# ScalarE's function tables asked for by name ahead of the waits, in a two-layer hybrid decoder step

## The chip, the core and the metric

The kernel runs on one core of a Trainium2 chip. The metric is the device time of one execution in microseconds, the median of several runs. The engines of the core work side by side and meet only through semaphores: TensorE (matmuls, PE in the profile), VectorE (DVE), ScalarE (ACT), GpSimd (POOL) and SyncE (SP), which issues most of the transfers of weights.

## What is computed

One inference step of a trunk with two layers, for a prompt of 512 tokens and 8 sample tokens with states of their own, all in float32:

```python
def _trunk(x, states, params):
    for l in range(DEPTH):                       # 2
        h = _rmsnorm(x, g_mix[l])
        y, st = _mix(h, ...)                     # w_in, four mixers, w_out
        x = x + y
        h = _rmsnorm(x, g_ffn[l])
        if l % 2 == 0:
            x = x + _swiglu(h, ...)              # 1024 -> 2816 -> 1024
        else:
            x = x + _moe(h, ...)                 # top 2 of 8 experts, 1024 -> 1408 -> 1024
    return _rmsnorm(x, g_final), new_states
```

The four mixers are an mLSTM, a gated DeltaNet, a short gated convolution and a gated linear attention (GLA). ScalarE evaluates these of their functions: the root of the mean square as `exp(-0.5 ln(...))` in every norm, the l2 norms of the DeltaNet's queries and keys and the norms of the heads; exponentials of the decays and gates; `silu` behind the DeltaNet's convolution, for two output gates and in both feed-forward parts; `sigmoid` for the mLSTM's output gate; and the logarithms of the log-sigmoids and softplus. It also copies matmul results out of PSUM, and makes the high half of every weight.

## The kernel before

All 520 tokens are kept transposed, features on partitions (`X`, 8 tiles of 128 x 520). Every matmul against a weight is done on two halves of a number, high and low: ScalarE copies a raw weight tile into its high half (`split`, line 1120 and, for the experts, `split_turn`, line 1515), VectorE makes the low half as the difference, and TensorE multiplies high by high, high by low and low by high (`unit`, line 620). One such weight tile is a "unit": 31 of the input projection (`z`), 8 of the output projection (`o`), then those of the feed-forward part.

Nothing is scheduled by a planner. The list `ORDER` (line 361) is written out by hand, and each engine walks through it with functions of its own under the same names, so that `("z", 9)` followed by `"l2q"` means for TensorE and for ScalarE that their share of unit 9 stands ahead of their share of l2q in their queues. An engine carries its instructions out in the order in which they are written, and an instruction waits at its place for its semaphores. The part of the list that matters here:

```python
("z", 8), "tails", ("z", 9), "l2q", ("z", 10), "l2", "gtok", ("z", 11),
...
("gst", 3), "gout", ("hn", 0), "mbc", ("z", 17), "mtok", ("gate", 1), ("z", 18), "mst",
("z", 19), "mlog", ("z", 20), "mout", ... ("z", 23), ("hn", 1), ("z", 24), "lg", ...
("ylo", 0), "sc", ("hn", 2), ...
```

On ScalarE `z(l, u)` splits unit u + 2 and then copies the result of unit u out of PSUM. Nearly all its other instructions go through `ex` (line 1128), so that most rows of ScalarE bear that line. The steps that the change touches are these.

- `rn`: Squares of X, then, when TensorE has summed them over the partitions (`ssq_p`), Ln and Exp.
- `tails`: copies of the last inputs of the convolution, then three Silu. `l2q`: two Squares of queries and keys. `l2`: a Ln for each of the two sums that TensorE makes (`l2_p`), then two Exp.
- `hn(i)`, the norm of the heads of mixer i (0 DeltaNet, 1 mLSTM, 2 GLA): a Square of the output, once VectorE has put the sample tokens into it (`dec_v`), which releases TensorE's sums (`hn_p`), then Ln and Exp.
- `gate(i)`: the Sigmoid (1) or Silu (2) of an output gate. `mlog`: the exponentials of the mLSTM's weights, four heads of four instructions.
- `router`: a copy of the router's logits, Ln and Exp of the norm of each token, and the scaled rows, which go to memory and are gathered for each expert.
- `group`: the dense feed-forward part of layer 0, in a loop of one round and a second one written out. Ahead of it ScalarE waits for `stored_g`.
- the end: `turn` for each of eight experts (line 1532, one ahead of a loop), then the last norm, with five Squares, Ln and Exp (line 1559 on).

The program holds no loads of tables as written. [...]

Of the kernel before, what the change touches and what calls it, by code (L numbers as in the profile page):

```python
# [125 lines left out]
def build(nc, A, O):  # L126

    with ExitStack() as ctx:
# [985 lines left out]
        def _(act):  # L1114
# [11 lines left out]

            def ex(out, in_, func, name="a_ord", **kw):
                return inc(act.activation(out, in_, func, **kw), name)  # L1128
# [49 lines left out]
            def rn(l, n):  # L1178

                if n % 2 == 0:  # L1180
                    for k in range(KT):
                        sq(l, n, k)
                act.wait_ge(sem["ssq_p"], n + 1)
                ex(halves(RS), PS[:, 4:6, 0:HALF], ACT.Ln, scale=1.0 / D, bias=EPSC)
                own(act, "a_ord")
                ex(RS, RS, ACT.Exp, "rs_a", scale=-0.5)
                if n == 0:
                    split_at(0)
                    split_at(1)
                for k in range(KT):  # L1190
                    act.wait_ge(sem["h_f"], n * KT + k + 1)
                    if k == 0:
                        act.wait_ge(sem["unit_done"], UB[l] + (0 if n % 2 == 0 else ZU + OU))
                    ex(Hhi[:, k, :], TH[:, k % 2, :], ACT.Copy, "h_hi")
# [32 lines left out]
            def tails(l):  # L1227
# [8 lines left out]
                inc(last, "tail_a")  # L1236
                W(act, "conv_v", l)
# [3 lines left out]
                ex(GZ, GZ, ACT.Silu, "silu_a")  # L1241

# [63 lines left out]
            def hn(l, i):  # L1306
                o_, sq = ((OG, SQG), (OM, DA), (OL, SQL))[i]
                W(act, "dec_v", l, i + 1)
# [9 lines left out]
            def gate(l, i):  # L1318

                own(act, "z_evac")  # L1320
                if i == 1:
                    ex(GB[:, 6:8, :], GB[:, 6:8, :], ACT.Sigmoid, "gate_a")
                else:
                    ex(LA[:, 6:8, :], LA[:, 6:8, :], ACT.Silu, "gate_a")

# [106 lines left out]
            def router():  # L1432

                act.wait_ge(sem["rt_p"], 1)
# [19 lines left out]
            for l in range(LAYERS):  # L1454
# [20 lines left out]
                base = ZU + OU  # L1475
                act.wait_ge(sem["stored_g"], 1)
# [26 lines left out]


            router()
            base = UB[1] + ZU + OU

# [38 lines left out]

            act.wait_ge(sem["turns_v"], 1)
# [6 lines left out]
            rows_out(final)  # L1554
            for i in range(NT):
                act.wait_ge(sem["final_v"], NT + i + 1)
                inc(act.activation(R2[0:TT, i, :], XTK[0:TT, i, :], ACT.Square), "final_a")
# [865 lines left out]
```

## Time and profile before

| | us |
|---|---|
| median of 3 runs | 2294.12 |
| lowest and highest of them | 2293.06, 2294.44 |
| the profiled execution, its own time | 2296.81 |
| its span in the trace | 2295.1 |

| engine | busy us | share of the span |
|---|---|---|
| TensorE | 1952.7 | 85% |
| VectorE | 1187.7 | 52% |
| ScalarE | 866.0 | 38% |
| GpSimd | 213.8 | 9% |

Shares of busy time are averages over stages of a very different kind: in the dense part and in the experts TensorE works nearly without a break, while in the mixers it often waits for one or two instructions of another engine. Times in rows are in us from the start of the span. The mean granted clock of TensorE over the span was 0.9 of its full speed.

### The profile page before, as it was taken

To read this page: it belongs to the slowest core of one execution; us is meant where nothing else is said; L and a number is where in the kernel's file an instruction comes from. 1 tells how busy PE (TensorE), PEld (TensorE's weight loads), DVE (VectorE), ACT (ScalarE), POOL (GpSimd) and SP (SyncE) were. 2 spreads that over 40 slices of the span, in tenths; PEclk is the share of its full clock that TensorE was granted. 3 is DMA by queue.
4 is the path that set the end of the run, shared out by engine and by line. 5 is a ranking of instruction groups with operands and counts; after the bars stand their busy time and mean duration, and the time that the engine had idled before them with its cause. 6 is when DMAs were issued, how large, how long until landed. Compare 5 with 4: busy or idle time off the path is not lost.

```text
span 2295.1 us, 35257 instructions
## 1 busy us (share of the span) xinstructions
PE 1952.7 (85%) x14245; PEld 1840.8 (80%) x14245; DVE 1187.7 (52%) x1759; ACT 866.0 (38%) x1289; POOL 213.8 (9%) x240
## 2 busy tenths in 40 slices
PE   4888869886899999968797598868799999999993
PEld 4877748785799999968787487857799999999982
DVE  4643423445433233347334334544678887887773
ACT  5421123332422122244311132423455655565552
POOL 2011200003200000010012000030000000000011
PEclk9988878897899999989888778979899999999995
DMA  4200001111673233222100001113577867787773
GB/s 135 85 28 19 10 20 38 57 55 43 250 278 105 80 92 97 96 48 71 46 10 19 20 28 57 55 40 105 165 242 260 265 217 239 258 266 218 247 236 86
DMA packets 72304, 269.07 MB, mean 117 GB/s; under 512 B 13600, under 2 KB 14000, under 8 KB 70144
## 3 DMA queue, kind: packets, MB, share of 16 engines
q1 hardware_dynamic: 61216, 219.77, 30.2%
q0 software_dynamic: 10976, 47.68, 6.3%
q8 instruction: 86, 1.41, 0.2%
q14 instruction: 26, 0.21, 0.0%
HBM read 233.16 MB, written 34.25 MB: 117 GB/s over the span
## 4 chain that ended last, share of the span: by engine, by line
PE 71%; DVE 16%; ACT 7%; issue 4%; DMA 2%; POOL 0%; DVEq 0%; POOLq 0%; SPq 0%; ACTq 0%
PE ps L618 69%; DVE sb_w_lo L2193 3%; DVE sb_s L1585 3%; ACT sb_s L1128 2%; DVE sb_s L1593 2%; DVE sb_afg L2229 1%; ACT L1128 1%; DVE sb_y L1585 1%; ACT sb_w_hi L1120 1%; DVE sb_w_lo L1576 1%; PE ps L718 1%; DVE sb_h_lo L1585 1%; PE ps L1060 1%; DMA sb_w_raw<-in_wd 1%; ACT sb_y L1128 0%
## 5 line engine op out<-in xcount | busy, mean ns | idle before, releaser
L618 PE MATMUL ps<-sb_h_hi,sb_w_hi 128*128 128x260 f32 x1952 | 581.3, 298 | 45.2 <-DVE sb_h_lo L1585 28.3
L618 PE MATMUL ps<-sb_h_hi,sb_w_lo 128*128 128x260 f32 x1952 | 568.4, 291 | 0.0
L618 PE MATMUL ps<-sb_h_lo,sb_w_hi 128*128 128x260 f32 x1952 | 568.2, 291 | 0.0
L618 PEld LDWEIGHTS ps<-sb_h_hi,sb_w_hi 128*128 128x128 f32 x1952 | 387.2, 198 | 58.3 <-issue 43.3
L618 PE MATMUL ps<-sb_hg,sb_w_hi 128*128 128x320 f32 x1408 | 377.9, 353 | 15.4 <-DVE sb_w_lo L2193 8.6
L618 PEld LDWEIGHTS ps<-sb_h_lo,sb_w_hi 128*128 128x128 f32 x1952 | 386.9, 198 | 2.3 <-issue 2.1
L618 PEld LDWEIGHTS ps<-sb_h_hi,sb_w_lo 128*128 128x128 f32 x1952 | 385.9, 198 | 0.0
L1120 ACT ACTIVATE sb_w_hi<-sb_w_raw 128x1024 fp32r<-128x1024 f32 (+1 forms) x140 | 153.1, 1094 | 602.9 <-PE ps L618 602.9
L1576 DVE TENSOR_TENSOR sb_w_lo<-sb_w_raw,sb_w_hi 128x1024 fp32r<-128x1024 f32 (+1 forms) x140 | 177.6, 1270 | 388.6 <-ACT sb_w_hi L1120 388.5
L1515 ACT ACTIVATE sb_w_hi<-sb_w_raw 128x1024 fp32r<-128x1024 f32 (+1 forms) x241 | 276.1, 1146 | 250.1 <-PE ps L618 235.6
L618 PE MATMUL ps<-sb_hg,sb_w_lo 128*128 128x160 f32 x1408 | 331.5, 235 | 0.0
L2193 DVE TENSOR_TENSOR sb_w_lo<-sb_w_raw,sb_w_hi 128x1024 fp32r<-128x1024 f32 (+1 forms) x240 | 317.6, 1323 | 0.0
L618 PEld LDWEIGHTS ps<-sb_hg,sb_w_hi 128*128 128x128 f32 x1408 | 265.2, 188 | 27.9 <-DVE sb_w_lo L2193 24.3
L618 PEld LDWEIGHTS ps<-sb_hg,sb_w_lo 128*128 128x128 f32 x1408 | 270.0, 192 | 0.0
L618 PE MATMUL ps<-sb_s,sb_con 128*128 128x260 f32 (+6 forms) x288 | 117.3, 579 | 118.0 <-DVE sb_s L1585 79.3
L618 PE MATMUL ps<-sb_ag,sb_w_hi 128*128 128x320 f32 x704 | 187.9, 353 | 2.2 <-DVE sb_w_lo L2193 1.8
L618 PE MATMUL ps<-sb_s 128*128 128x128 f32 (+1 forms) x1240 | 165.7, 288 | 19.3 <-DVE sb_s L1585 13.9
L618 PEld LDWEIGHTS ps<-sb_s,sb_con 128*128 128x128 f32 (+1 forms) x288 | 59.5, 250 | 152.7 <-issue 59.4
L618 PEld LDWEIGHTS ps<-sb_s 128*128 128x128 f32 x1240 | 156.1, 202 | 26.1 <-DVE sb_s L1585 15.7
L618 PE MATMUL ps<-sb_ag,sb_w_lo 128*128 128x160 f32 x704 | 166.1, 236 | 0.0
L618 PEld LDWEIGHTS ps<-sb_ag,sb_w_hi 128*128 128x128 f32 x704 | 133.1, 189 | 6.2 <-issue 3.1
L618 PEld LDWEIGHTS ps<-sb_ag,sb_w_lo 128*128 128x128 f32 x704 | 135.4, 192 | 0.0
(261 smaller groups left out, 2422.7 us busy)
## 6 DMA issues: line engine op xcount, KB each, us to landing
sb_w_raw<-in_wgu SPq DMA_DIRECT2D x223, 512.0 KB, 4.0
sb_w_raw<-in_wd SPq DMA_DIRECT2D x80, 704.0 KB, 7.3
sb_w_raw<-in_wz SPq DMA_DIRECT2D x62, 512.0 KB, 3.5
rows_y<-sb_s POOLq DMA_DIRECT2D x16, 1280.0 KB, 27.8
sb_w_raw<-in_wo SPq DMA_DIRECT2D x16, 512.0 KB, 3.6
rows_y<-sb_x POOLq DMA_DIRECT2D x16, 320.0 KB, 5.5
sb_x<-in_xT SPq DMA_DIRECT2D x8, 260.0 KB, 5.4
rows_h<-sb_rows POOLq DMA_DIRECT2D x5, 416.0 KB, 4.9
```

Of the source, the lines that this page charges most:

```text
L618: return pe.matmul(out, lhsT, rhs, start=start, stop=stop, skip_group_check=True)
L718: last = pe.transpose(M[c][:, i * P:(i + 1) * P], src[:, c * C:(c + 1) * C], ident)
L1060: last = pe.transpose(PS[0:ST_, (6 if s == 0 else 4) + m // 4, (m % 4) * P:(m % 4) * P + P], YT[:, m, s * ST_:(s + 1) * ST_], ident)
L1120: inc(act.activation(Whi[:, s, 0:k * P], Wraw[:, raw, 0:k * P], ACT.Copy), "w_hi")
L1128: return inc(act.activation(out, in_, func, **kw), name)
L1515: inc(act.activation(split_e(i)[0][:, 0:n], raw[:, 0:n], ACT.Copy), "w_hi")
L1576: inc(dve.tensor_tensor(Wlo[:, s, 0:k * P], Wraw[:, raw, 0:k * P], Whi[:, s, 0:k * P].bitcast(F32), ALU.subtract), "w_lo")
L1585: return inc(dve.tensor_tensor(out, a, b, op), name)
L1593: return inc(dve.scalar_tensor_tensor(out=out, in0=a, scalar=s1, in1=b, op0=op, op1=op2), name)
L2193: inc(dve.tensor_tensor(lo[:, 0:n], raw_e(i)[1][:, 0:n], hi[:, 0:n].bitcast(F32), ALU.subtract), "w_lo")
L2229: inc(dve.tensor_reduce(out, PS[:, bank, 0:2 * CAP].rearrange("p (w n) -> p n w", w=2), AX.X, ALU.add), name)
```

## The change

A helper `table(name)` is added, which asks for a table by name where it stands, and ten calls of it. The build still puts in what is missing. Where a call asks for a table that is needed next anyway, the load that the build would have put in later falls away. No other instruction is moved, and the other engines' programs are the same.

```diff
--- before.py
+++ after.py
@@ -1124,6 +1124,12 @@
                     l = int(g >= UB[1])
                     split(g, kind_of(g - UB[l]), g % SPLIT, g % RAW, 16 * (g // RAW + 1))
 
+            EXP, LN, SILU, SIGMOID = "exp_and_others", "natural_log", "silu_and_others", "sigmoid_and_others"
+
+            def table(name):
+
+                act.preload_act_table_set(name)
+
             def ex(out, in_, func, name="a_ord", **kw):
                 return inc(act.activation(out, in_, func, **kw), name)
 
@@ -1180,6 +1186,7 @@
                 if n % 2 == 0:
                     for k in range(KT):
                         sq(l, n, k)
+                table(LN)
                 act.wait_ge(sem["ssq_p"], n + 1)
                 ex(halves(RS), PS[:, 4:6, 0:HALF], ACT.Ln, scale=1.0 / D, bias=EPSC)
                 own(act, "a_ord")
@@ -1234,11 +1241,13 @@
                                           CB[:, j, T + KCH - 1:CW - 1].rearrange("p (b w) -> p b w", w=KCH)[:, :, 1:4],
                                           ACT.Copy)
                 inc(last, "tail_a")
+                table(SILU)
                 W(act, "conv_v", l)
                 own(act, "tail_a")
                 ex(CB[:, :, 0:T], CY[:, :, 0:T], ACT.Silu, "silu_a")
                 ex(CB[:, :, T:TOK], CY[:, :, T + KCH - 1:CV:KCH], ACT.Silu, "silu_a")
                 ex(GZ, GZ, ACT.Silu, "silu_a")
+                table(LN)
 
             def l2q(l):
                 own(act, "silu_a")
@@ -1305,6 +1314,7 @@
 
             def hn(l, i):
                 o_, sq = ((OG, SQG), (OM, DA), (OL, SQL))[i]
+                table(LN)
                 W(act, "dec_v", l, i + 1)
                 if i != 1:
                     own(act, "o_a")
@@ -1317,11 +1327,13 @@
 
             def gate(l, i):
 
+                table(SIGMOID if i == 1 else SILU)
                 own(act, "z_evac")
                 if i == 1:
                     ex(GB[:, 6:8, :], GB[:, 6:8, :], ACT.Sigmoid, "gate_a")
                 else:
                     ex(LA[:, 6:8, :], LA[:, 6:8, :], ACT.Silu, "gate_a")
+                table(EXP)
 
             def mbc(l):
                 W(act, "hn_v", l, 3)
@@ -1431,6 +1443,7 @@
 
             def router():
 
+                table(LN)
                 act.wait_ge(sem["rt_p"], 1)
                 ex(halves(LGT), PS[0:8, 6:8, 0:HALF], ACT.Copy, "rexp_a")
                 act.wait_ge(sem["ssq_p"], 2 * LAYERS)
@@ -1473,6 +1486,7 @@
                 if l == 1:
                     break
                 base = ZU + OU
+                table(SILU)
                 act.wait_ge(sem["stored_g"], 1)
 
                 def group(e, last):
@@ -1544,6 +1558,7 @@
                         turned(it + 1)
                     split_turn(it, 2 * GF + m)
 
+            table(SILU)
             act.wait_ge(sem["turns_v"], 1)
             final = act.value_load(NI[0:1, 0:1], min_val=EXPERTS - 1, max_val=EXPERTS * ROUNDS - 1)
             split_turn(0, -1)
@@ -1552,6 +1567,7 @@
             with act.Fori(0, final) as before:
                 turn(before + 1, before)
             rows_out(final)
+            table(LN)
             for i in range(NT):
                 act.wait_ge(sem["final_v"], NT + i + 1)
                 inc(act.activation(R2[0:TT, i, :], XTK[0:TT, i, :], ACT.Square), "final_a")
```

The program of ScalarE goes from 48 loads to 47. At three places the rows of ScalarE's queue are shown, first as before, then as changed.

Behind `tails` of layer 0, up to the Ln of `l2` (`sb_w_hi` is a split, `sb_ga<-sb_s` the Silu of the convolution, `sb_s<-sb_ga` the two Squares, `sb_s<-ps,sb_con` the two Ln):

```order
L1128 ACTIVATE sb_ga<-sb_s 128x6x512 [waits conv_v]
L1128 ACTIVATE sb_ga<-sb_s 128x6x8
L1128 ACTIVATE sb_ga<-sb_ga 128x1040
L1120 ACTIVATE sb_w_hi<-sb_w_raw 128x1024 [waits unit_done,w_raw2]
L1128 ACTIVATE sb_gb<-ps 128x520 [waits rex_a,rows_v,unit_done]
L1128 ACTIVATE sb_s<-sb_ga 128x1040 [waits silu_a]
L1128 ACTIVATE sb_s<-sb_ga 128x1040
L1120 ACTIVATE sb_w_hi<-sb_w_raw 128x1024 [waits unit_done,w_raw0]
L1128 ACTIVATE sb_gb<-ps 128x520 [waits unit_done]
L1128 ACT_TABLE_LOAD
L1128 ACTIVATE sb_s<-ps,sb_con 128x1040 [waits l2_p] x2
L1128 ACT_TABLE_LOAD
```

```order
L1134 ACTIVATE sb_ga<-sb_s 128x6x512 [waits tail_a,conv_v]
L1134 ACTIVATE sb_ga<-sb_s 128x6x8
L1134 ACTIVATE sb_ga<-sb_ga 128x1040
L1131 ACT_TABLE_LOAD
L1120 ACTIVATE sb_w_hi<-sb_w_raw 128x1024 [waits unit_done,w_raw2]
L1134 ACTIVATE sb_gb<-ps 128x520 [waits rex_a,rows_v,unit_done]
L1134 ACTIVATE sb_s<-sb_ga 128x1040 [waits silu_a]
L1134 ACTIVATE sb_s<-sb_ga 128x1040
L1120 ACTIVATE sb_w_hi<-sb_w_raw 128x1024 [waits unit_done,w_raw0]
L1134 ACTIVATE sb_gb<-ps 128x520 [waits unit_done]
L1134 ACTIVATE sb_s<-ps,sb_con 128x1040 [waits l2_p] x2
L1134 ACT_TABLE_LOAD
```

The load ahead of the two Ln has gone up to behind the last Silu, ahead of a split, a copy out of PSUM and the two Squares.

The norm of the heads of the DeltaNet, `hn(0)` of layer 0 (`sb_s<-ps 128x512` are the two copies of the output out of PSUM, the first 128x1040 is the Square, the second the Ln, the third the Exp):

```order
L1128 ACTIVATE sb_s<-ps 128x512 [waits out_p] x2
L1128 ACTIVATE sb_s<-sb_s 128x1040 [waits o_a,dec_v]
L1128 ACT_TABLE_LOAD
L1128 ACTIVATE sb_s<-ps,sb_con 128x1040 [waits hn_p]
L1128 ACT_TABLE_LOAD
L1128 ACTIVATE sb_s<-sb_s 128x1040 [waits a_ord]
```

```order
L1134 ACTIVATE sb_s<-ps 128x512 [waits out_p] x2
L1131 ACT_TABLE_LOAD
L1134 ACTIVATE sb_s<-sb_s 128x1040 [waits o_a,dec_v]
L1134 ACTIVATE sb_s<-ps,sb_con 128x1040 [waits hn_p]
L1134 ACT_TABLE_LOAD
L1134 ACTIVATE sb_s<-sb_s 128x1040 [waits a_ord]
```

The load has gone from between Square and Ln to ahead of the Square. `hn(1)` and `hn(2)`, and the three of layer 1, have it in the same way.

The router (`sb_con<-ps` is the copy of the logits, the two `sb_rs_tok` are Ln and Exp):

```order
L1128 ACTIVATE sb_s<-sb_x 128x520 [waits ssum_v,wo_add]
L1128 ACTIVATE sb_con<-ps 8x520 [waits rt_p]
L1128 ACT_TABLE_LOAD
L1128 ACTIVATE sb_rs_tok<-ps,sb_con 104x5 [waits ssq_p]
L1128 ACT_TABLE_LOAD
L1128 ACTIVATE sb_rs_tok<-sb_rs_tok 104x5 [waits a_ord]
L1128 ACTIVATE sb_rows_1<-sb_x_tok,sb_rs_tok 104x1024 [waits rs_a,stored_g,xtk_v]
```

```order
L1134 ACTIVATE sb_s<-sb_x 128x520 [waits ssum_v,wo_add]
L1131 ACT_TABLE_LOAD
L1134 ACTIVATE sb_con<-ps 8x520 [waits rt_p]
L1134 ACTIVATE sb_rs_tok<-ps,sb_con 104x5 [waits ssq_p]
L1134 ACT_TABLE_LOAD
L1134 ACTIVATE sb_rs_tok<-sb_rs_tok 104x5 [waits a_ord]
L1134 ACTIVATE sb_rows_1<-sb_x_tok,sb_rs_tok 104x1024 [waits rs_a,stored_g,xtk_v]
```

The load ahead of the Ln has gone up to ahead of the copy.

## Rows read from the trace of the kernel before

**Rows 1.** The page's chain that ended last: share of the span by engine.

```profile
PE 71%; DVE 16%; ACT 7%; issue 4%; DMA 2%; POOL 0%; DVEq 0%; POOLq 0%; SPq 0%; ACTq 0%
```

**Rows 2.** Groups of ScalarE's instructions: busy us, mean ns, idle before, releaser.

```profile
L1128 ACT ACT_TABLE_LOAD x43 | 55.2, 1283 | 8.6 <-DMA sb_x<-in_xT 7.7
```

**Rows 3.** Timeline around l2, layer 0: start, us, engine, line, operation, idle before.

```profile
105.91 2.02 ACT L1128 ACTIVATE sb_s<-sb_ga 128x1040 f32<-128x1040 f32 x2
...
109.16 1.91 PE L618 MATMUL ps<-sb_s,sb_con 128*128 128x260 f32 x8
...
110.98 1.28 ACT L1128 ACT_TABLE_LOAD   x1
...
112.28 1.13 ACT L1128 ACTIVATE sb_s<-ps,sb_con 128x1040 f32<-128x1040 f32 x1
...
113.55 1.99 PE L618 MATMUL ps<-sb_s,sb_con 128*128 128x260 f32 x8 [2.48 <-ACT sb_s L1128]
```

**Rows 4.** Timeline around hn(0), layer 0.

```profile
327.60 0.60 ACT L1128 ACTIVATE sb_s<-ps 128x512 f32<-128x512 f32 x1 [2.08 <-PE ps L618]
328.29 1.07 ACT L1128 ACTIVATE sb_s<-sb_s 128x1040 f32<-128x1040 f32 x1
329.37 1.28 ACT L1128 ACT_TABLE_LOAD   x1
...
329.41 2.02 PE L618 MATMUL ps<-sb_s,sb_con 128*128 128x260 f32 x8 [1.85 <-ACT sb_s L1128]
331.47 1.13 ACT L1128 ACTIVATE sb_s<-ps,sb_con 128x1040 f32<-128x1040 f32 x1 [0.81 <-PE ps L618]
```

**Rows 5.** Timeline around hn(1), layer 0.

```profile
440.16 0.59 ACT L1128 ACTIVATE sb_ga<-ps 128x520 f32<-128x520 f32 x1
...
440.65 1.06 ACT L1128 ACTIVATE sb_y<-sb_s 128x1040 f32<-128x1040 f32 x1
...
441.76 2.02 PE L618 MATMUL ps<-sb_y,sb_con 128*128 128x260 f32 x8 [2.66 <-ACT sb_y L1128]
```

**Rows 6.** Timeline of ScalarE at hn(2), layer 0.

```profile
540.22 1.07 ACT L1128 ACTIVATE sb_s<-sb_s 128x1040 f32<-128x1040 f32 x1 [17.05 <-DVE sb_s L1850]
```

**Rows 7.** Timeline around the router's norm.

```profile
1596.88 1.07 PE L618 MATMUL ps<-sb_con,sb_s 128*104 128x1 f32 x10
1596.99 0.59 ACT L1128 ACTIVATE sb_con<-ps 8x520 f32<-8x520 f32 x1 [2.01 <-PE ps L618]
...
1598.89 0.27 ACT L1128 ACTIVATE sb_rs_tok<-ps,sb_con 104x5 f32<-104x5 f32 x1
```

**Rows 8.** Timeline at the first expert's first units.

```profile
1629.95 1.28 ACT L1128 ACT_TABLE_LOAD   x1
...
1630.87 0.49 DVE L2229 TENSOR_REDUCE sb_afg<-ps 128x160 f32<-128x320 f32 x1 [0.43 <-PE ps L618]
...
1631.49 1.04 ACT L1515 ACTIVATE sb_w_hi<-sb_w_raw 128x1024 fp32r<-128x1024 f32 x1
...
1633.20 0.42 PE L618 MATMUL ps<-sb_hg,sb_w_hi 128*128 128x320 f32 x1 [0.31 <-DVE sb_w_lo L2193]
```

**Rows 9.** Timeline at gate, mlog and the last norm; the chain's dense part.

```profile
362.25 1.06 ACT L1120 ACTIVATE sb_w_hi<-sb_w_raw 128x1024 fp32r<-128x1024 f32 x1 [2.20 <-PE ps L618]
...
376.42 1.28 ACT L1353 ACTIVATE sb_y<-sb_y,sb_s 128x128 f32<-128x128 f32 x4 [0.22 <-DVE sb_y L1585]
...
617.80 375.59 PE ps L618 x3132
...
2270.55 0.30 ACT L1559 ACTIVATE sb_rs_tok<-sb_ss_tok,sb_con 104x5 f32<-104x5 f32 x1 [3.28 <-DVE sb_ss_tok L2278]
```

**Rows 10.** Windows of TensorE: length, busy (matmuls), granted clock, DMA share, GB/s.

```profile
549.00:553.00 4.00, 0.00 (x1) 1.00 0.00 0
553.30:556.70 3.40, 3.40 (x18) 0.51 0.00 0
556.80:560.20 3.40, 3.40 (x30) 1.00 0.00 0
```

## The prediction, made before the changed kernel was run

> **What bounds the kernel now.** I read the chain that ended last first. TensorE holds 71% of it and ScalarE 7% [rows 1], so a table load can only matter where it lies on one of the short stretches in which TensorE waits for ScalarE. Next I read the groups of ScalarE's instructions: the loads, 43 in the largest group, 48 in all with the groups of two, one, one and one that are not shown, take 1283 ns each, and the engine is idle before the 43 for only 8.6 us together, 7.7 of it the start of the program [rows 2]. That is the first thing to see: in the kernel before, a load does not wait for what its ACTIVATE waits for. It starts when the instruction ahead of it is done, and the wait stands on the ACTIVATE behind it. Then I read the timeline around every load, for two questions: what follows it on ScalarE, and what TensorE does meanwhile.
>
> The order of the two kernels' instructions on ScalarE answers how much is moved. 33 of the 48 loads stand at the same place. Of the other 15, six go ahead of the Square in hn, two from the Ln of l2 up to the end of tails, two from the exponentials of mlog up to the Sigmoid, one ahead of the first copy of router, one from the first Silu of the experts up to the wait for the number of turns, one ahead of the last five Squares, and two at the entry of the dense part become one. So the sum has few terms. I work them out in layer 0; the same rows stand some 983 us later for layer 1.
>
> **l2, once a layer: a gain of 1.17 us.** Before, ScalarE finishes z(10), loads at 110.98 and starts the first Ln at 112.28 without idling, while TensorE's sums of squares began at 109.16 and took 1.91, so ended at 111.07 [rows 3]. TensorE then sits idle for 2.48 until that Ln is through. With the load done earlier the Ln can start at 111.07 plus the 0.04 that such a handover takes (331.47 against 329.41 + 2.02 in [rows 4]), at 111.11. Gain: 112.28 - 111.11 = 1.17. The moved load is put ahead of the split of z(11), the evacuation of z(9) and the two Squares, which end up 1.28 later. The first Square ended near 106.97 (half of the pair at 105.91 that took 2.02) and would end at 108.25; TensorE asks for it at 109.16, when z(10) is done, so 0.9 of cover is left. The second ends at 109.2, before ScalarE's next split can start. The cover is thin: if it failed the price would be what is left of 1.28. Behind it late next is TensorE's own work, the second sums. Bounds 0 and 1.28; I take 1.17.
>
> **hn(0), once a layer: a loss of 1.22 us.** Here the move goes the wrong way. Before, the order was copy, Square, load, Ln. The Square starts at 328.29, right behind the copies of the output, and the load at 329.37 runs while TensorE, released by the Square, does its sums from 329.41 to 331.43; even then ScalarE is idle for 0.81 before the Ln at 331.47 [rows 4]. So the old load is fully under TensorE's 2.02. In the changed kernel it stands ahead of the Square, and nothing gives it cover: the operand of the Square (dec_v) is long there, since ScalarE does not idle for it. Load 328.22 to 329.50, Square at 329.51 instead of 328.29: +1.22. TensorE's sums, the Ln, the exponential and the pair of broadcasts behind follow one on another and all move by it. Bounds 0 (if the load were absorbed) and 1.28.
>
> **hn(1), once a layer: a loss of 1.41 us.** The same pattern, with one difference. The Square at 440.65 starts before the evacuation of z(23) has ended (440.16 + 0.59 = 440.75), and TensorE, idle for 2.66, waits for it at 441.76 [rows 5]. With the load between them: 440.77 to 442.05, Square at 442.06 instead of 440.65, which is +1.41. z(24) is queued on TensorE behind these sums, so everything there moves too. Bounds 0 and 1.41.
>
> **hn(2): nothing.** The engine idles before that Square for 17 us in each layer, for the decode step of VectorE [rows 6], and the load would sit in that hole; before, it was under TensorE's sums.
>
> **router: a gain of 0.90 us.** Copy at 1596.99, then the load, Ln at 1598.89; TensorE's sums for the Ln began at 1596.88 and took 1.07, so they were ready at 1597.95 [rows 7]. ScalarE was idle for 2.01 before the copy, which covers the load in its new place. The Ln can start at 1597.99: gain 0.90, and all of the reciprocal root, the scaled rows and the gather hang on it. Bounds 0 and 1.28.
>
> **Experts: a gain of 0.31 us.** The load at 1629.95 stands ahead of the first Silu and the next split, which starts at 1631.49 [rows 8]. Without it the split is next held by the end of TensorE's second unit, which VectorE sees at 1630.87, so it starts 0.62 earlier. TensorE however waited only 0.31 for that split's second half, at 1633.20, and is bound by itself from there. In its new place the load lies in ScalarE's wait for the number of turns. Bounds 0 and 0.62.
>
> **The rest: nothing.** The Exp table asked for behind the Sigmoid fits into the 2.20 of idling before the split at 362.25, and the load it replaces was hidden, since the exponential at 376.42 had still 0.22 to wait for VectorE [rows 9]. In the dense part one load goes, but TensorE runs there from 617.80 for 375.59 without a break on the chain [rows 9], so it is not waiting for ScalarE. The last Ln idles 3.28 behind its load already [rows 9]. All the loads between a Ln and the Exp that follows it stay, each in the open.
>
> **Sum.** 2 x (1.22 + 1.41 - 1.17) - 0.90 - 0.31 = 2.92 - 1.21 = +1.71 us. The profiled execution took 2296.81 us with a span of 2295.1; it should become 2298.5 with a span of 2296.8. It lies 2.7 above the median of the runs, 2294.12, which becomes **2295.8 us**. A measurement of this kernel can tell about 0.2% (4.6 us) from no change, so this is no change that can be seen, the other way than the change is named for.
>
> The price of a load is read where nothing else holds back the next instruction: from 110.98 to 112.28, its 1.28 and 0.02 between [rows 3]. [...]
>
> **Rivals.**
>
> The clock. After a pause of TensorE, its granted clock is sometimes low for a while. [...] Chance of three or four: 12 in 100.
>
> The loads of hn cost nothing, because something that the rows do not show lets the Square start as before. Then only the gains are left: 2294.12 - 2.34 - 1.21 = 2290.6. Against it: loads and ACTIVATEs never overlap in any row that I read. 10 in 100.
>
> The gains, and the clock with them. [...] 4 in 100.
>
> The change does not do what it says: the places of the loads on the chip have no effect, since they ran ahead of their waits before. 2294.1, 6 in 100.
>
> A load moved ahead of an ACTIVATE costs more than its own 1.28, because the engine has to be empty around it. If it were twice the row, the four places in hn would add 4 x 1.28 = 5.1: 2300.9. Against it is the 0.02 of [rows 3]. [...] 2 in 100.
>
> **How the numbers follow.** The forecast, with up to two low stretches on top, has 66 in 100. Slower by over 0.2% (above 2298.7) are the clock at three or four places and the dearer load, 12 + 2 = 14. Faster by over 0.2% (below 2289.5) is the case of 2287.9 with 4, and 2 of the 10 of its neighbour. That leaves 80 for no change. The range goes from 2290.5, the gains without the losses, to 2300.0, three low stretches on the forecast (2295.8 + 4.1). It leaves out the 4 below and most of the 14 above.
>
> **What the profile of the changed kernel would show.** 47 loads instead of 48. The first Ln of l2 in each layer about 0.04 behind the end of TensorE's sums, with a pause of TensorE of 1.3 instead of 2.48. In hn(0) and hn(1) a load between the last evacuation or copy and the Square, TensorE's pause before the sums longer by 1.2 and 1.4, and ScalarE idle for about 2.1 between Square and Ln instead of 0.81. In router the Ln about 1.0 behind the copy. From 0 to 110 us the two traces should agree. The start of the dense part should lie +1.5 against before, the end of layer 1's mixers +2.9, the experts +1.7. I would be wrong if the Square of hn started as soon behind the copies as before, if l2's Ln still started 1.2 after the sums, or if TensorE's matmuls of z(24) ran at the low clock.

## The result

The changed kernel took **2307.36 us** (median of 5 runs, 2305.71 to 2308.69), the kernel before 2294.12 beside it. The ratio is 1.0051, with a 95% interval from 1.0032 to 1.0069, so the change makes the kernel slower by 7 to 16 us. The forecast was 2295.8 with a range up to 2300.0: wrong, and outside its range. The profiled execution took 2308.18 us with a span of 2306.5, 11.4 us above the one of before, at a mean granted clock of 0.899.

The rows of the changed kernel that answer to those of before follow in the same order. The chain's shares by engine, for [rows 1]:

```profile
PE 70%; DVE 16%; ACT 6%; issue 4%; DMA 2%; POOL 0%; DVEq 0%; POOLq 0%; SPq 0%; ACTq 0%
```

ScalarE's share fell and the kernel got slower. The groups of table loads, for [rows 2], are now split by the line that asks for them (L1131 is the new call by name). There are 47, of 1283 ns as before:

```profile
L1131 ACT ACT_TABLE_LOAD x25 | 32.1, 1283 | 0.4
L1134 ACT ACT_TABLE_LOAD x21 | 26.9, 1283 | 8.7 <-DMA sb_x<-in_xT 8.3
...
L1577 ACT ACT_TABLE_LOAD x1 | 1.3, 1283 | 0.0
```

In the trace of before, 46 of the 48 loads stand ahead of an Exp, Ln, Silu or Sigmoid that is another function than the last of these four. The other two stand ahead of the first Square (7.74) and of a split at the entry of the dense part (619.68).

Timeline around l2, layer 0, for [rows 3]:

```profile
104.76 1.28 ACT L1131 ACT_TABLE_LOAD   x1
...
107.51 2.02 ACT L1134 ACTIVATE sb_s<-sb_ga 128x1040 f32<-128x1040 f32 x2
...
109.39 1.91 PE L618 MATMUL ps<-sb_s,sb_con 128*128 128x260 f32 x8
...
111.34 1.13 ACT L1134 ACTIVATE sb_s<-ps,sb_con 128x1040 f32<-128x1040 f32 x1
...
112.61 1.99 PE L618 MATMUL ps<-sb_s,sb_con 128*128 128x260 f32 x8 [1.31 <-ACT sb_s L1134]
```

The load is gone from between the sums and the Ln. The sums end at 109.39 + 1.91 = 111.30 and the Ln starts 0.04 later; TensorE's pause is 1.31 instead of 2.48. The gain of 1.17 is there.

Timeline around hn(0), for [rows 4], and around hn(1), for [rows 5], both in layer 0:

```profile
324.23 0.60 ACT L1134 ACTIVATE sb_s<-ps 128x512 f32<-128x512 f32 x1 [2.08 <-PE ps L618]
324.85 1.28 ACT L1131 ACT_TABLE_LOAD   x1
326.14 1.07 ACT L1134 ACTIVATE sb_s<-sb_s 128x1040 f32<-128x1040 f32 x1
...
327.26 3.18 PE L618 MATMUL ps<-sb_s,sb_con 128*128 128x260 f32 x8 [3.07 <-ACT sb_s L1134]
...
330.48 1.13 ACT L1134 ACTIVATE sb_s<-ps,sb_con 128x1040 f32<-128x1040 f32 x1 [3.27 <-PE ps L618]
```

```profile
437.61 0.58 ACT L1134 ACTIVATE sb_ga<-ps 128x520 f32<-128x520 f32 x1
438.21 1.28 ACT L1131 ACT_TABLE_LOAD   x1
439.51 1.07 ACT L1134 ACTIVATE sb_y<-sb_s 128x1040 f32<-128x1040 f32 x1
...
440.63 3.68 PE L618 MATMUL ps<-sb_y,sb_con 128*128 128x260 f32 x8 [4.08 <-ACT sb_y L1134]
```

Read the brackets first: the pauses grew from 1.85 to 3.07 and from 2.66 to 4.08, by the 1.22 and 1.42 of the forecast. Then read the duration ahead of them: the same eight matmuls take 3.18 and 3.68 instead of 2.02, at a granted clock of 0.61 and 0.54 instead of 1.00 (windows of just these stretches). That was not in the sum. In hn(0) ScalarE then idles 3.27 for them, not 2.1.

Timeline at the router's norm, for [rows 7]: the Ln is 1.00 behind the copy, where it was 1.90.

```profile
1608.86 1.28 ACT L1131 ACT_TABLE_LOAD   x1
1610.85 0.59 ACT L1134 ACTIVATE sb_con<-ps 8x520 f32<-8x520 f32 x1 [0.71 <-PE ps L618]
1611.85 0.27 ACT L1134 ACTIVATE sb_rs_tok<-ps,sb_con 104x5 f32<-104x5 f32 x1 [0.41 <-PE ps L618]
```

TensorE's pause of 0.31 at the first expert (1633.20 before) is gone too. So every wait came out as worked out, and the total is off by ten. Following the start times of equal rows down the two chains shows where (us, difference is changed less before):

| place | before | changed | difference |
|---|---|---|---|
| second sums of l2, layer 0 | 113.55 | 112.61 | -0.94 |
| outputs ahead of hn(0) | 319.48 | 316.27 | -3.21 |
| pair of broadcasts behind hn(0) | 335.03 | 334.04 | -0.99 |
| head sums of hn(1) | 441.76 | 440.63 | -1.13 |
| VectorE behind z(24) | 459.52 | 460.05 | +0.53 |
| last ACTIVATE ahead of llog | 483.20 | 484.65 | +1.45 |
| behind llog | 498.24 | 504.96 | **+6.72** |
| dense part | 617.80 | 624.73 | +6.93 |
| layer 1, head sums of hn(0) | 1312.45 | 1317.02 | +4.57 |
| layer 1, last ACTIVATE ahead of llog | 1466.25 | 1474.56 | +8.31 |
| layer 1, behind llog | 1481.28 | 1494.91 | **+13.63** |
| router's rows | 1600.79 | 1613.75 | +12.96 |
| last experts' rows stored | 2240.50 | 2251.78 | +11.28 |

Not every entry of this table belongs to the change: an experiment below shows the same instructions 5 to 6 us apart at hn(0) from one execution to another. The two large steps are at llog, the small matmuls that form the gated attention's scores (64 records a layer, two for each of the 32 instructions), which the change does not touch. TensorE's groups, shapes apart (busy us, mean ns, idle before), first of the kernel before, then of the changed one; the first line is llog in both layers, the second the head sums of hn(1):

```profile
L618 PE MATMUL ps<-sb_s 128*128 128x64 f32 x128 | 14.7, 276 | 4.3 <-DVE sb_s L1585 4.3
...
L618 PE MATMUL ps<-sb_y,sb_con 128*128 128x260 f32 x16 | 4.0, 395 | 5.3 <-ACT sb_y L1128 5.3
```

```profile
L618 PE MATMUL ps<-sb_s 128*128 128x64 f32 x128 | 25.3, 394 | 3.6 <-DVE sb_s L1601 3.6
...
L618 PE MATMUL ps<-sb_y,sb_con 128*128 128x260 f32 x16 | 7.3, 640 | 8.2 <-ACT sb_y L1134 8.2
```

The windows of llog say that this is TensorE's clock, granted at 1.00 of its full speed or at 0.56 over the group; columns as in [rows 10], before, then changed:

```profile
486.70:488.90 2.20, 0.04 (x1) 0.00 (x0) 2.20 (x4) 1.97 (x4) 0.00 (x0) 1.00 0.00 0
488.90:496.30 7.40, 7.36 (x64) 7.22 (x64) 4.31 (x5) 0.00 (x0) 0.00 (x0) 1.00 0.46 142
```

```profile
488.50:490.30 1.80, 0.09 (x1) 0.00 (x0) 1.80 (x3) 1.74 (x3) 0.00 (x0) 1.00 0.00 0
490.30:503.00 12.70, 12.63 (x64) 12.44 (x64) 4.36 (x6) 0.00 (x0) 0.00 (x0) 0.56 0.26 83
```

The pause ahead is shorter in the changed kernel (1.80 for 2.20), the units ahead of it ran at full clock in both (1.00 from 475.00 on), and still llog is granted 1.00 in one and 0.56 in the other.

### The profile page after: what moved, and what is told of

The parts are those of the page before. It is cut to its first block, busy times and chain, and to the rows that moved or that the text cites. A ratio compares the mean times of both kernels' runs of the same rounds, so it can differ in the third digit from the quotient of the medians.

```text
span 2306.5 us, 35256 instructions
## 1 busy us (share of the span) xinstructions
PE 1960.3 (85%) x14245; PEld 1847.6 (80%) x14245; DVE 1187.6 (51%) x1759; ACT 865.0 (38%) x1288; POOL 213.8 (9%) x240
## 3 DMA queue, kind: packets, MB, share of 16 engines
q8 instruction: 86, 1.41, 0.2%
## 4 chain that ended last, share of the span: by engine, by line
PE 70%; DVE 16%; ACT 6%; issue 4%; DMA 2%; POOL 0%; DVEq 0%; POOLq 0%; SPq 0%; ACTq 0%
PE ps L618 68%; DVE sb_w_lo L2209 3%; DVE sb_s L1601 3%; DVE sb_s L1609 2%; ACT sb_s L1134 2%; DVE sb_afg L2245 1%; DVE sb_y L1601 1%; ACT sb_w_hi L1120 1%; DVE sb_w_lo L1592 1%; DMA sb_w_raw<-in_wd 1%; ACT L1134 1%; DVE sb_h_lo L1601 1%; PE ps L1060 1%; PE ps L718 1%; ACT sb_y L1134 0%
## 5 line engine op out<-in xcount | busy, mean ns | idle before, releaser
L618 PE MATMUL ps<-sb_s 128*128 128x128 f32 (+1 forms) x1240 | 179.0, 303 | 18.1 <-DVE sb_s L1601 12.7
L618 PEld LDWEIGHTS ps<-sb_s 128*128 128x128 f32 x1240 | 169.4, 217 | 24.7 <-DVE sb_s L1601 14.5
L1134 ACT ACTIVATE sb_s<-ps 128x512 f32<-128x512 f32 (+6 forms) x120 | 55.7, 498 | 216.8 <-PE ps L618 195.6
```

Of the source, the lines that this page charges most:

```text
L618: return pe.matmul(out, lhsT, rhs, start=start, stop=stop, skip_group_check=True)
```

## The experiments

Each kernel was run beside the kernel before on the same chip; the chips differ between the groups of runs, so kernels are compared by their ratios. Differences in us are made from the ratio, times 2294. Each kernel has one trace, of one execution; the time is of four to twelve runs. In the first group parts of the change are done or undone, and work is shifted.

**Only the loads of hn.** The kernel before with this one addition:

```
             def hn(l, i):
                 o_, sq = ((OG, SQG), (OM, DA), (OL, SQL))[i]
+                table(LN)
                 W(act, "dec_v", l, i + 1)
```

> The kernel before with one part of the change alone: a load of the Ln table asked for ahead of the Square in all six hn. Theory A (waits alone): four of the six loads lie in the open, 2 x (1.22 + 1.41) = +5.3 us, 2299.4. Theory B (clock): the same 5.3 us, and on top the small matmuls of llog behind them at the low clock in each layer, as in the changed kernel (5.3 us a layer there), since everything behind hn now starts at other moments: up to +16 us, 2310. Which of the two it is shows in the 64 matmuls of llog: 7.4 us in all at the high clock, 12.6 at the low.

Measured: 2314.9 us, ratio 1.0091 [1.0075, 1.0108], +21 us. The sums at hn(0) took 3.0, those at hn(1) 3.6, and llog took 12.7 in both layers. The harm of the change is in these moves.

**Everything but the loads of hn.** The changed kernel without that line:

> The changed kernel without the load ahead of the Square in hn (so the build puts it between Square and Ln as before); all other nine calls stay. Theory A: only the gains are left, 2.34 + 0.90 + 0.31 = 3.5 us, 2290.6. Theory B: the gains in waits are the same, but work behind l2 is moved by 1.2 us against before too, so that a stretch at the low clock may come or go at other places: between 2286 and 2302, and llog at 7.4 or 12.6 us whatever the waits.

Measured: 2287.0 us, ratio 0.9973 [0.9962, 0.9984], -6 us (3.7 to 8.7), where the waits of this half of the change give 3.55 (2 x 1.17 + 0.90 + 0.31). llog and the sums are at full clock (granted 1.00), 14.7 and 4.0 us for both layers, as before. The two halves add up to +15, the whole change measured +12.

**Two Squares at the start.** The kernel before with all work 1.2 us later (the result is overwritten):

```
             def rn(l, n):
+                if n == 0:
+                    act.wait_ge(sem["load_x0"], 8 * KT)
+                    for _ in range(2):
+                        ex(squares(n)[:, 0, :], X[:, 0, :], ACT.Square)
+                        own(act, "a_ord")
```

> The kernel before with two Squares more (their result is thrown away) ahead of the first one, so that all the rest is the same work, later by about 1.3 us. Theory A: +1.3 us and nothing else, 2295.4, llog at 7.4 us in both layers. Theory B: the low stretches lie differently against the work, so the time moves by more or less than 1.3 us, by up to 10 us either way, and with it how long llog takes.

Measured: 2297.7 us, ratio 1.0017 [1.0001, 1.0034], but the ten runs go from 2292.3 to 2308.1. In the profiled one llog is slow in layer 0 and not in layer 1, with the same pause right ahead (timeline of TensorE):

```profile
485.85 13.92 PE L618 MATMUL ps<-sb_s 128*128 128x64 f32 x64 [2.17 <-DVE sb_s L1590]
...
1476.14 7.36 PE L618 MATMUL ps<-sb_s 128*128 128x64 f32 x64 [2.17 <-DVE sb_s L1590]
```

So llog can fall to the low clock (0.50 over these 13.92 us, 1.00 over the 7.36) with no load moved at all. The two layers were not alike before it, though: in layer 0 the sums at hn(0) and hn(1) took 2.81 and 2.51 us, in layer 1 2.02 both times, behind the same pauses of 1.85 and 2.66.

**The load of hn(0) alone, of hn(1) alone.** As the first kernel, with `if i == 0:` or `if i == 1:` ahead of the call.

> The kernel before, and of the whole change only the load ahead of hn(0)'s Squares, in both layers. The pause ahead of the head sums grows by 1.2 us and the sums take 3.1 us in place of 2.0, so 2.3 us a layer: 2298.8 us if nothing else moves. Theory A (llog falls to the low clock because of the long pause and slow sums at hn(1), 46 us ahead of it): llog stays at 7.4 us in both layers, 2299 us. Theory C (llog falls whenever the work ahead of it ends a microsecond or two later or earlier than in the kernel before, whatever caused it, as the two extra Squares at the start did): llog takes over 10 us in at least one layer, 2304 to 2310 us.

Measured: 2313.5 us, ratio 1.0062 [1.0041, 1.0084], +14. llog took 13.92 us in both layers, at a granted clock of 0.50:

```profile
489.57 13.92 PE L618 MATMUL ps<-sb_s 128*128 128x64 f32 x64 [2.17 <-DVE sb_s L1593]
...
1482.84 13.92 PE L618 MATMUL ps<-sb_s 128*128 128x64 f32 x64 [2.17 <-DVE sb_s L1593]
```

> The kernel before, and of the whole change only the load ahead of hn(1)'s Squares, in both layers. The pause ahead of the head sums grows by 1.4 us and the sums take 3.7 us in place of 2.0: 3.1 us a layer, 2300.3 us if nothing else moves. Theory A: llog takes 12.6 us in both layers as in the changed kernel, 2310.8 us. Theory C: llog takes over 10 us in one layer or both, as it happens to fall, 2305 to 2311 us; then the same is to be seen with hn(0) alone.

Measured: 2314.5 us, ratio 1.0075 [1.0056, 1.0094], +17. llog took 12.6 us in layer 0 and 13.9 in layer 1, the sums of hn(1) 6.6 for both layers. The loads of one norm, one a layer, cost +14 and +17 where all six cost +21; the intervals overlap. That the long pause at hn(1) is needed for the low clock at llog fell with hn(0): there hn(1)'s pause is as before (5.3 us for both layers) and llog is at its slowest. The slow sums at hn(1), the other half of theory A, were there (5.1 us for both layers instead of 4.0), so this kernel alone does not clear them. In each of these traces the edit goes with a slow llog, as theory C has it.

The trace of hn(1)'s load shows one thing more. Up to hn(1) of layer 0 this kernel's instructions are those of the kernel before, and yet its head sums of hn(0) stand 6.28 us earlier than in [rows 4] and take longer behind the same pause:

```profile
323.13 2.81 PE L618 MATMUL ps<-sb_s,sb_con 128*128 128x260 f32 x8 [1.85 <-ACT sb_s L1134]
```

The kernel before with all dummies (below) likewise has the outputs ahead of hn(0) at 314.00 instead of 319.48, before its first dummy. Differences of this size ahead of hn(0) are therefore from one execution to another, and a trace that differs there from the one before says nothing of the edit.

**The changed kernel, shifted.** Four Squares at its start instead of none.

> The changed kernel with four extra Squares of 128x520 at the very start of ScalarE's work (their result is overwritten), which put all that follows 2.5 us later and alter nothing else. Theory A: llog stays at 12.6 us in both layers and the head sums at 3.2 and 3.7, 2310 us. Theory C: the clock stretches fall elsewhere: llog is back at 7.4 us in one layer or both, 2299 to 2305 us, or at other places the clock is lower.

Measured: 2314.7 us, ratio 1.0074 [1.0057, 1.0092]. llog stays slow in both layers (25.3 us) and the sums at 3.0 to 3.2 and 3.7. So a shift does not bring the clock back as it took it, which theory C would have it do. Of the kernels in which nothing is added ahead of llog, the kernel before and the one without hn's loads have it fast in both layers, the one with two Squares in one, and the other seven in neither. Among the traces taken the full clock at llog is the exception, and that of the kernel before is one.

In the second group TensorE's pauses are filled with dummy matmuls that nobody reads, and nothing else changes (`ltok` is a group of small matmuls of the gated attention, some 20 us ahead of llog and behind a pause of 4.97):

```
+            def fill(l, u, n):
+                if n:
+                    W(pe, "z_evac", l, u - 1)
+                for _ in range(n):
+                    mm(PS[:, 2 * (u % 2), 384:512], ident, ones)
...
             def hn(l, i):
+                fill(l, (17, 24, 29)[i], (10, 16, 0)[i])
                 W(pe, "hsq_a", l, i + 1)
...
             def ltok(l):
+                fill(l, 27, 20)
                 W(pe, "lke_v", l)
...
             def llog(l):
+                fill(l, 29, 7)
                 W(pe, "ki_v", l)
```

**Changed kernel, dummies ahead of the head sums.**

> The changed kernel, and on TensorE's queue, ahead of the wait for the head sums, 10 dummy matmuls (128x128 with 128 columns, read by nobody) at hn(0) and 16 at hn(1), in both layers. They lie in the pauses of 3.06 and 4.08 us that the moved load left, and take an estimated 2.1 and 3.4 us. Theory A (TensorE's clock falls behind a pause because the engine did nothing in it, and that is what the change pays): the head sums take 2.0 us again in place of 3.19 and 3.68, and with the earlier end of the low stretch the 64 small matmuls of llog may also come back to 7.4 us from 12.6; 1.2 + 1.7 a layer gives 2301.6 us without llog, 2291 with it. Theory B (the clock is low at fixed moments of the run, whatever TensorE does there): the sums stay at 3.2 and 3.7 us, the whole at 2307 us or up to 2 us above it.

Measured: 2306.5 us, ratio 1.0045 [1.0028, 1.0061]. The sums are back at 2.02. Timeline of TensorE at hn(1), the first row with its 16 dummies (x32, two records each), the second the sums:

```profile
432.85 3.73 PE L618 MATMUL ps<-sb_con 128*128 128x128 f32 x32
...
437.09 2.02 PE L618 MATMUL ps<-sb_y,sb_con 128*128 128x260 f32 x8 [0.51 <-ACT sb_y L1142]
```

llog took 26.8 us for both layers, so curing the sums does not cure it. Of the 5.5 us that the sums gave back the ratio shows 1.4 and the median 0.9: the profiled run is 5.8 ahead of the changed kernel's at the router and 2.7 at the end of the experts, and llog cost 1.5 more.

**Changed kernel, dummies ahead of ltok and llog.**

> The changed kernel, and on TensorE's queue 20 dummy matmuls ahead of ltok's wait (the pause of 4.97 us at 463.6) and 7 ahead of llog's wait (the pause of 1.8 us at 488.5), in both layers; the head sums are as in the change. Theory A (what TensorE did in the pauses just ahead decides its clock): llog's 64 matmuls take 7.4 us in place of 12.6, ltok's 32 matmuls behind the long pause are also shorter by an estimated 2 us, and the whole comes to 2307.4 - 10.6 - 4 = 2293 us, with the head sums still at 3.2 and 3.7. Theory B: llog stays at 12.6 us, the whole at 2307 us.

Measured: 2295.4 us, ratio 0.9994 [0.9981, 1.0006]. llog took 14.6 us for both layers, at a granted clock of 1.00.

**Changed kernel, only the 7 dummies ahead of llog.**

> The changed kernel with only the 7 dummy matmuls in the 1.8 us pause right ahead of llog, without the 20 ahead of ltok. If the short pause right ahead of llog is what lets the clock fall: llog 7.4 us in both layers, ltok's 32 matmuls still some 5 us, 2297 us. If it is the long pause of 4.97 us ahead of ltok, 20 us earlier: llog stays at 12.6 us and the whole at 2307 us.

Measured: 2298.5 us, ratio 1.0 [0.9986, 1.0013], from 1.0051. Seven matmuls of no use, in a pause of 1.8 us, take back 12 us by the ratios. That is as much as the change had cost, but the kernel before gains 6 us from the same dummies (below); with them in both kernels the change still costs 5.7 us (1.0000 against 0.9975, about 5 on either side). Timeline of TensorE, dummies and llog:

```profile
489.18 1.83 PE L618 MATMUL ps<-sb_con 128*128 128x128 f32 x14 [0.17 <-ACT sb_gb L1143]
490.84 7.32 PE L618 MATMUL ps<-sb_s 128*128 128x64 f32 x64
```

llog runs 7.32 in both layers (granted 1.00), while the sums of hn stay slow (7.5 us for hn(1)). The pause right ahead of llog is therefore the lever, not the 4.97 ahead of ltok.

**Changed kernel, all dummies.**

> The changed kernel with the dummy matmuls of both other kernels: 10 and 16 ahead of the head sums, 20 ahead of ltok, 7 ahead of llog, in each layer. Theory A: both gains, 2307.4 - 5.8 - 14.6 = 2287 us, head sums 2.0 us and llog 7.4. Theory B: 2307 us or slightly above.

Measured: 2290.2 us, ratio 0.9975 [0.9966, 0.9985]. One of its twelve runs took 3776.4 us and is left out; the others lie between 2285.7 and 2291.4.

**Kernel before, all dummies** (8 and 12 ahead of the sums, where its pauses are shorter):

> The kernel before with dummy matmuls in the same four pauses as in the changed kernel with all of them (8 and 12 ahead of the head sums, 20 ahead of ltok, 7 ahead of llog), where the change then measured 2290.2 us. With TensorE's clock held at those places what is left of the change is its waits: by my sum +1.7 us, with the pauses at hn(0) and hn(1) 1.2 and 1.4 us a layer longer, l2 1.2 shorter; less what the first 320 us gained by their clock in the changed kernel (about 2 us a layer). So 2288 to 2292 us; a layer-0 difference at the head sums of hn(0) and hn(1) of +1.2 and +1.4 us. If the rest of the loss is also elsewhere, this kernel comes to 2283 us or below.

Measured: 2285.8 us, ratio 0.9955 [0.9938, 0.9971]. With the clock held at those places (sums 2.02 and llog 7.3 us, granted 1.00) the change costs 4.6 us by the ratios (4.4 between medians, from different chips), where the waits say 1.7. The intervals (each about 2 to 4 us wide on a side) don't tell these apart. In the two profiled runs the stretch from the outputs ahead of hn(0) to VectorE behind z(24) grows by 3.2 us (+2.59 at 314.0, +5.80 at 452.1), beside 1.22 + 1.41 = 2.63 of the forecast.

**Kernel before, 7 dummies ahead of llog.**

> The kernel before with 7 dummy matmuls ahead of llog's wait in both layers (they lie in its pause of 2.2 us). Theory D (the kernel before stands at an edge: in most of its runs llog has the full clock in both layers, and in its runs near 2300 us it hasn't in one): the fast majority is unchanged, the runs near 2300 us are gone, the median is 2291 to 2294 us and the mean clock of every run is 0.902 or more. Theory A (the kernel before is well clear of the low clock at llog, and only the moved loads bring it): nothing changes, runs near 2300 us are as many as before (about a third of the latest 17).

Measured: 2290.5 us, ratio 0.9975 [0.996, 0.999]. Of the 31 runs of the kernel before beside it 10 took 2299 us or more, at a mean clock of 0.897 to 0.899; of the 12 with the dummies none did, and all have 0.901 or more. That fits theory D, by which in about a third of its runs the kernel before has a slow llog too; but no trace of such a run was taken, and the times don't show it by themselves. Theory D leaves the fast majority where it was, and it moved too: the fastest run went from 2290.7 to 2286.4. Both kernels have about a third of their runs in an upper group (11 of 31 from 2298.4 up, 4 of 12 from 2296.1 up), so the same gain of about 5 us in every run fits as well. The mean gain is shown, its split over the runs is not.

What makes the two groups is not shown either. The rows offer a candidate, the stretch ahead of hn(0): from 156.13 to 227.32 the kernel before took 71.2 us, the kernel with hn(1)'s load alone 68.6 for the same rows, and at hn(0) they are 6.28 apart. The profiled run here (2296.65, of the upper group) has its hn(0) sums at 329.24, as late as the kernel before.

**hn(0)'s load, and the two Squares, each with the 7 dummies.**

> The kernel before with the load ahead of hn(0)'s Squares and 7 dummy matmuls ahead of llog. Without the dummies it took 2313.5 us with llog at 13.9 us in both layers. Theory D: llog at 7.3 us, so 13 us less: 2300 us, which is the kernel before with dummies plus 2.3 us a layer and what the clock does between the two. If hn(0)'s load costs more than its wait and its slow sums, 2304 us or more.

Measured: 2299.0 us, ratio 1.0011 [0.9999, 1.0023]: by the ratios 12 below the same kernel without them, and by the medians 8.5 above the kernel before with dummies, on the same chip (8.3 by the ratios). Per layer the profile has 1.2 for the pause and 1.0 for the sums of hn(0), and then 1.6 more at hn(1), whose pause is unchanged but whose sums and z(24) take 11.32 instead of 9.72. That makes 7.6 in two layers.

> The kernel before with two extra Squares at the start (everything 1.2 us later) and 7 dummy matmuls ahead of llog. Without the dummies it took 2297.7 us, its runs from 2292 to 2308, llog low in one layer of the profiled run. Theory D: the spread shrinks to some 4 us and the median comes to that of the kernel before with dummies plus 1.2 us, 2292 to 2295 us. Theory A: 2297.7 us and the same spread.

Measured: 2294.7 us, ratio 0.9996 [0.9982, 1.0009]. By the ratios 5 us less than without the dummies, but the spread (2290.7 to 2301.1) is not the 4 us expected; llog is at 14.6 in the profiled run (2300.8), so the rest of the spread is elsewhere. Beside the kernel before with the same dummies the two Squares cost 4.8 us, where their own time is 1.2.

In the third group the change's tool is used for what pays.

**One table for Ln and Exp.** The changed kernel asks for a set that holds both, no longer ahead of the Squares of hn or in router, and in rn ahead of its Squares and not at all for n = 1, where the set is still in:

```
-            EXP, LN, SILU, SIGMOID = "exp_and_others", "natural_log", "silu_and_others", "sigmoid_and_others"
+            EXP, LN, SILU, SIGMOID = "natural_log_exp_and_others", "natural_log_exp_and_others", "silu_and_others", "sigmoid_and_others"
...
             def hn(l, i):
-                table(LN)
...
             def router():
-                table(LN)
```

> The table set that holds both Ln and Exp is asked for by name at ten places, where the changed kernel alternates between two sets: 17 loads instead of 47. No load is left between a Ln and its Exp, none in hn, none in rows, none in the router. Theory A: some 14 loads of 1.3 us that lay in the open go (the first Square, three rn, two l2, four hn, two lg, the router, the end), those of rows perhaps too, and the 3.5 us of the calls: 20 to 27 us less than before, 2267 to 2274. Theory B: the same, give or take up to 10 us for the clock.

Measured: 2273.6 us, ratio 0.9913 [0.9896, 0.993], faster than both. ScalarE's group of loads:

```profile
L1131 ACT ACT_TABLE_LOAD x17 | 21.8, 1283 | 7.3 <-DMA sb_con<-in_con 7.0
```

30 loads are gone, 22 that the build had put in and 8 asked for by name. All 17 that are left bear the line of the call by name (21.8 us for all), so with this set the build put in none, neither from Ln to Exp nor back. How many of them lay in the open was not counted one by one; beside the changed kernel the ratio fell by 32 us. llog is slow here as well (26.2 us for both layers).

**The same with all dummies.**

> The kernel with one function table for Ln and Exp (17 table loads, 2273.6 us), and the dummy matmuls ahead of the head sums, ltok and llog. In that kernel llog took some 5.7 us more than before in the first layer. Theory A: llog 7.4 us in both layers, ltok shorter, the whole at 2262 us (2273.6 less some 5.7 a layer); the pauses at hn are shorter here (2 to 2.5 us), so the dummies there can cost up to 1.2 us each where they outlast the pause. Theory B: 2274 us, or up to 5 us above it.

Measured: **2261.5 us**, ratio 0.9847 [0.983, 0.9865], the fastest here, 1.5% under the kernel before. llog took 14.6 us for both layers, the sums of hn(1) 3.8. By the ratios the dummies are worth 15 us here.

## Why the prediction was wrong

**The waits were right, one by one.** l2's Ln is 0.04 behind the sums, hn(0) +1.22 (forecast 1.22), hn(1) +1.42 (1.41), router -0.90 (0.90), the experts' pause of 0.31 gone, 47 loads. A moved load cost what the row said and no more. At hn(1) it is 1.30 from the load's start at 438.21 to the Square at 439.51, which speaks against the dearer load (2 in 100).

**The step that failed is the rival called the clock.** That is a low granted clock behind a pause, as the 0.51 behind 4.00 us without a matmul in [rows 10]. I gave it a place and a price, and both were wrong. The price, 1.36 us for a stretch, came from one pair of windows over dense matmuls: 18 at 0.51 against 30 at 1.00, 12 fewer at 3.4/30 us [rows 10]. Two of it are what 2287.9 lies below 2290.6, and three are the 4.1 of the range. No run shows it as the price behind hn or at llog. The measured ones are: sums of hn(0) +1.1 a layer, sums of hn(1) with z(24) +1.7, llog +5.3. llog was granted 0.56 on the mean of its 12.7 us, so a low stretch there cost four times the price that I had read. As to the place, I looked only behind the pauses that the change lengthens. The largest item stands behind a pause that the change does not lengthen, 46 us on. The criterion that I named for hn(1) missed by its own wording: z(24) is at full clock but for its start (1.00 from 444.31 to 450.00), and the loss is in the eight sums ahead of it.

**The account.** Waits +1.7; sums of hn(0) +2.2, of hn(1) +3.3, llog +10.6, together +17.8 for two layers. The profiled runs differ by 11.4, so 6.4 net came back elsewhere. Ahead of hn(0) it was 2.0 in layer 0 (-3.21, of which 1.17 is l2's wait) and 2.3 in layer 1; between hn(0) and hn(1) 1.7 and 1.3; in the experts 1.4 (12.96 to 11.28, less the wait of 0.31). Against that, 0.9 a layer was lost between z(24) and llog; the rest is in smaller pieces. The pieces ahead of hn(0) are smaller than what one execution differs from another there (6.28), so they can't be credited to the change, and neither can the surplus of the kernel without hn's loads (-6 where its waits give -3.55), whose hn(0) is as early as in the trace with hn(1)'s load alone. I had given a gain of this kind 4 in 100.

**The chances.** 80 in 100 for no change and 14 for slower was a verdict on the waits with the clock as an aside. The profile of before had 7.4 us of llog at full clock behind a 2.2 us pause, and the sums behind 1.85 and 2.66. At the 0.51 of [rows 10] each of these groups could take up to its own time again, an estimate from that row; had I put only half of that at stake, it was (2.0 + 2.0 + 7.4) / 2 a layer, 11.4 us in all, and the range would have reached 2307. The half is chosen now, knowing the result; the groups and their times were there to be read.

**What is shown and what is open.** Shown: the harm is in hn's loads (whole +12, they alone +21, without them -6); and the low clock at llog (0.56 instead of 1.00) is about half of it, as with seven dummies ahead of llog in both kernels llog takes 7.3 us and the change costs 5.7 us instead of 11.7. With all dummies in both it costs 4.6, which the intervals don't tell from the 1.7 of the waits. The low clock at llog is not tied to a particular pause either, since hn(0)'s load alone or hn(1)'s alone goes with it, and one execution with two Squares at the start had it.

Open: what in TensorE's past decides whether a group keeps its clock. The rows show equal pauses (2.17) with either outcome, within one run. Over all traces, a layer each, the sums of hn(0) took 2.98 to 3.18 us in all 14 cases behind 3.07, and 2.02 in 11 of 14 behind 1.85; those of hn(1) took 2.91 to 3.84 in all 12 cases behind 4.08, and 2.02 in 11 of 16 behind 2.66. So in these traces the longer pauses went with slow sums every time, and the shorter ones sometimes. Without dummies ahead of it, llog was slow in all 11 layers in which the sums of hn(1) were slow, and in four of the nine in which they took 2.02; two of those four are the changed kernel with its sums cured by dummies. Slow sums are thus a sign of a slow llog but not needed for it. Open too is what makes the second group of runs in the kernel before.

## What to carry to other kernels

When a change moves waits by a microsecond in a kernel that TensorE bounds, list every group of small matmuls behind a pause, also those that the change does not touch, and widen the range by what each would cost at the other clock (here, at 0.50 to 0.56 of full speed, 5.3 to 6.6 us for one of 7.4, up to 1.8 for one of 2.0). Profile the unchanged kernel more than once, to see what an execution does by itself. Try the same cure on both kernels: dummies on the changed one alone seemed to take back the whole loss, beside the cured kernel before it was half. Here a load moved ahead of its wait paid where that wait was for something late (l2 1.17 us, router 0.90); ahead of an instruction whose operand was ready it was a plain delay (hn(0) 1.22, hn(1) 1.42), so look at what the old place was hidden under. Before moving table loads, see whether one set serves two neighbours: that removed 30 of 47 here.

## What the runs showed of the hardware

- A long group of small matmuls can run at the low clock nearly from end to end: llog took 7.3 or 12.6 to 13.9 us for the same work, at granted 1.00 or at 0.56 to 0.50.
- Seven dummy matmuls in a pause of 1.8 to 2.2 us kept the full clock at the next work (llog at 7.3 us, granted 1.00) in both layers in every profiled run that had them (eight kernels, four of them with 20 more some 20 us ahead); 16 in a pause of 4.1 us did the same for the head sums (2.02 us, granted 1.00, for 3.68 at 0.54). With one table for Ln and Exp the dummies took 2273.6 to 2261.5 us.
- The same instructions ran up to 6.3 us apart within the first 330 us from one execution to another (head sums of hn(0) at 329.41 and 323.13), and the same eight matmuls behind the same pause of 1.85 us took 2.02 or 2.81 (granted 1.00 and 0.69).
- The kernel before has runs from 2290.7 to 2303.2 us on one chip, with the mean clock falling from 0.904 to 0.897 as the time rises: five runs of it don't show that spread (2292.2 to 2300.2 beside the changed kernel).
